# Down projection of eleven of sixteen tiles as seven half-by-half block products instead of eight, with the sums formed on GpSimd

**Trace summary.** One profiled execution on the slowest core, in us unless ns is written; L12 is line 12 of the kernel. 1 busy time (PEld: TensorE's weight loads), 2 busy tenths in 40 slices (PEclk: granted clock), 3 DMA queues, 4 the chain that ended last, 5 costly groups with the idle time before them and its releaser, 6 DMA issues.

```text
span 2488.3 us, 40504 instructions; the slowest of 8 cores (2479.7 to 2488.3 us)
## 1 busy us (share of the span) xinstructions
PE 2444.3 (98%) x12140; PEld 1136.1 (46%) x12140; DVE 1975.1 (79%) x3267; ACT 1137.2 (46%) x1742; POOL 1290.3 (52%) x980
## 2 busy tenths in 40 slices
PE   8899999999999999999999999999999999999998
PEld 3345444444444444444444444444444444444453
DVE  5877797887969788796978879788897978889713
ACT  2553461634626264462625437263552625346270
POOL 5764283663917357281644828265381735638160
PEclk9999999999999999999999999999999999999999
DMA  9779599744747465474745547474564746545452
GB/s 180 188 146 204 168 223 258 220 171 171 219 144 233 151 209 179 170 220 153 228 153 182 200 161 229 152 221 163 174 206 149 241 153 207 180 161 199 143 178 103
DMA packets 78823, 459.66 MB, mean 185 GB/s; under 512 B 10865, under 2 KB 13169, under 8 KB 31761
## 3 DMA queue, kind: packets, MB, share of 16 engines
q1 hardware_dynamic: 61378, 380.42, 44.9%
q0 software_dynamic: 17232, 76.65, 14.9%
HBM read 446.33 MB, written 55.82 MB: 202 GB/s over the span
## 4 chain that ended last, share of the span: by engine, by line
PE 93%; DMA 3%; POOL 1%; issue 1%; DVE 1%; ACT 1%; DVEq 0%; ACTq 0%; POOLq 0%; SPq 0%
PE bank L444 33%; PE bank L462 33%; PE bank L313 13%; PE bank L407 8%; PE bank L494 2%; DMA sb_wring<-wblk 2%; PE bank L422 1%; DMA sb_wring<-wscr 1%; PE bank L352 1%; PE bank L477 1%; DMA wscr<-sb_wring 1%; POOL sb_acc L1422 0%; PE bank L340 0%; POOL sb_xrt L1506 0%; POOL sb_xrt L1504 0%
## 5 line engine op out<-in xcount | busy, mean ns | idle before, releaser
L996 DVE SCALAR_TENSOR_TENSOR bank<-sb_vext,sb_params,bank 128x512 f32<-128x512 f32 x1740 | 1154.4, 750 | 0.0
L444 PE MATMUL bank<-sb_hT,sb_wring 128*128 128x512 bf16 x3904 | 847.7, 379 | 1.2 <-DMA sb_wring<-wblk 1.2
L462 PE MATMUL bank<-sb_wring,sb_rb 128*128 128x512 bf16 x3808 | 827.9, 379 | 4.3 <-DMA sb_wring<-wscr 4.3
L444 PEld LDWEIGHTS bank<-sb_hT,sb_wring 128*128 128x128 bf16 x3904 | 381.9, 98 | 461.9 <-issue 3.9
L462 PEld LDWEIGHTS bank<-sb_wring,sb_rb 128*128 128x128 bf16 x3808 | 372.1, 98 | 452.6 <-issue 5.2
L1483 POOL TENSOR_TENSOR sb_stat<-sb_stat,sb_mhalf 128x1 f32<-128x1 f32 (+1 forms) x65 | 37.8, 581 | 745.7 <-DVE sb_stat L1208 745.7
L802 ACT ACTIVATE sb_rtmp<-bank 128x512 f32<-128x512 f32 (+1 forms) x525 | 307.3, 585 | 207.5 <-PE bank L444 203.7
L812 ACT ACTIVATE sb_rb<-sb_rtmp 128x512 bf16<-128x512 f32 (+1 forms) x524 | 325.0, 620 | 48.5 <-ACT sb_rtmp L802 0.7
L313 PE MATMUL bank<-sb_xT,sb_wring 128*128 128x512 bf16 x1440 | 326.4, 382 | 0.0
L704 ACT ACTIVATE sb_tmp<-sb_acc 128x512 f32<-128x512 f32 x64 | 38.2, 621 | 568.3 <-DVE sb_acc L1001 567.7
L1195 DVE TENSOR_TENSOR sb_xrt<-bank,sb_xrt 128x512 f32<-128x512 f32 x128 | 88.1, 688 | 260.3 <-PE bank L462 247.9
(11 more groups left out here) (168 smaller groups left out, 1967.4 us busy)
## 6 DMA issues: line engine op xcount, KB each, us to landing
sb_wring<-wscr SPq DMA_DIRECT2D x305, 1024.0 KB, 4.9
sb_xrt<-xp SPq DMA_DIRECT2D x64, 512.0 KB, 12.3
yp<-sb_xrt POOLq DMA_DIRECT2D x60, 512.0 KB, 5.3
sb_wring<-wblk POOLq DMA_DIRECT2D x21, 1024.0 KB, 16.9
wscr<-sb_wring SPq DMA_DIRECT2D x18, 1024.0 KB, 13.9
sb_xT<-xpt POOLq DMA_DIRECT2D x15, 1024.0 KB, 13.7
sb_xrt<-wblk POOLq DMA_DIRECT2D x4, 1024.0 KB, 15.0
wscr<-sb_xrt SPq DMA_DIRECT2D x3, 1024.0 KB, 8.6
```

What stands on the lines that cost most here:

```text
L444: mm = pe.e.matmul(out, w[:, k, i * 128:(i + 1) * 128], HT(t)[:, k, 0:T], start=k == 0, stop=k == 7)
L462: mm = pe.e.matmul(o[0:n, :], rb[:, m, c * 128:(c + 1) * 128], w[:, k, :], start=qd == 0 and k == 0, stop=qd == 3 and k == 7)
L996: dve.e.scalar_tensor_tensor(out=o[:], in0=src, scalar=wk, in1=o[:], op0=ALU.mult, op1=ALU.add).then_inc(s_tap.h, s_tap.tick((t, c, k)))
```

**Timings so far.**

- times, three runs: 2494.34, 2489.71, 2854.99 us (median 2494.34)
- profiled execution, slowest core: 2488.3 us span (other cores 2479.7 to 2487.3)
- TensorE busy: 98%, 12140 matmuls; granted clock 0.99
- VectorE / ScalarE / GpSimd busy: 79% / 46% / 52%
- matmul of up (L444), down (L462): x3904, x3808
- chain that ended last: PE 93%, DMA 3%, others 1% or less
- reload of a weight block from scratch: x305, 1024 KB, 4.9 us from issue to landing
- cast load of a weight block (GpSimd's queue): x21, 1024 KB, 16.9 us
- GpSimd, 128x1024 f32 tensor_tensor (L1495): 2362 ns
- TensorE, us in the up / down projection of the tile at 765 us: 55 of 55 / 56 of 56
- DMA in the same two stretches: 230 GB/s, 0.75 busy / 151 GB/s, 0.42 busy

**Computes.**

```python
D_MODEL, SEQ, D_FF = 1024, 8192, 4096        # batch 8, one stream per core
def trunk_layer(x, ...):
    z = x @ w_in + b_in                        # 1024 -> 1536: u | a | g, 512 each
    v = a * jax.nn.sigmoid(g)
    mix = jnp.concatenate([pool_mixer(u_ext, ...), conv_mixer(v_ext, ...)], axis=-1)
    h = layer_norm(DN_ALPHA * x + mix @ w_out + b_out, ln1_g, ln1_b)
    f = jnp.square(jax.nn.relu(h @ w_up)) @ w_down      # 1024 -> 4096 -> 1024
    y = layer_norm(DN_ALPHA * h + f, ln2_g, ln2_b)
# pool_mixer: trailing means over 2/4/8/16 frames minus the frame, one 128x128 map per group
# conv_mixer: causal depthwise convolution of width 31, LayerNorm over 512 channels, silu
```

**Patch.** Tiles 4 to 14 (eleven tiles) compute the down projection by a seven-product scheme of the Strassen-Winograd kind. The 512 tokens are split into two halves, the 4096 rows of the weights in two and the 1024 columns in two; each product is one 256-token half (or sum of halves) by a 2048x512 block (or sum of blocks): 32 matmuls, two weight blocks of 1 MB. `s_dn` tick (t, "w", 2p+q, r) is product p, row block q, token chunk r. Four sums of hidden halves are made by GpSimd in every such tile (`pool_hidden`, 16 instructions over 128x1024 bf16 elements), a shared product is added on GpSimd after ScalarE has copied it (`act_prod1`, `pool_shared`), and VectorE adds the products into the rows (seven small functions). The eight blocks of sums of weights are made once, in 16 pieces spread over tiles 1 to 4 (5, 5, 5 and 1), on GpSimd: two loads of 512 KB of f32, four tensor_tensor of 128x512, two casting stores to the scratch tensor. Such a tile reads 14 down blocks instead of 8. The staging space of the pieces is half of `acc` and half of `mix`, which the next tile's last taps and silu write too.

```diff
+SEQ7 = (13, 14, 15, 16, 23, 24, 25, 26, 21, 22, 27, 28, 19, 20)
+NSCR = 29
+W0 = 4
+PIECES = {1: range(0, 5), 2: range(5, 10), 3: range(10, 15), 4: range(15, 16)}
+def seven(t, n_ptiles):
+    return t != "s" and W0 <= t < n_ptiles - 1
...
-        out += [(i, b) for b in range(5, NBLK)]
+        out += [(i, b) for b in range(5, 13)]
+        out += [(i, b) for b in (range(NBLK, NBLK + 14) if seven(i, n_ptiles) else range(13, NBLK))]
...
-    wscr = dt("wscr", [NBLK, 128, 4096], "Internal", BF16)
+    wscr = dt("wscr", [NSCR, 128, 4096], "Internal", BF16)
...
+        s3 = [mix[:, 4:8, :].rearrange("p a n -> p (a n)").rearrange("p (a n) -> p a n", a=8),
+              acc[:].rearrange("p a n -> p (a n)").bitcast(BF16)[:, 2048:4096].rearrange("p (a n) -> p a n", a=8)]
+        stage = [acc[:, 2, :], acc[:, 3, :], mixf[:, 1024:1536], mixf[:, 1536:2048]]
+        hTf = hT[:].rearrange("p a n -> p (a n)").bitcast(F32)
+        prod1 = [hTf[:, 0:512], hTf[:, 512:1024]]
...
+        s_tl = [ev(f"w_sums_in{k}", 16) for k in range(2)]
+        s_ts = [ev(f"w_sums_out{k}", 16) for k in range(2)]
+        s_tc = ev("w_sums")
+        s_s1, s_s2, s_s3, s_s4 = (ev(f"hidden_sum{k}") for k in (1, 2, 3, 4))
+        s_p1, s_yw, s_yp = ev("prod1_copied"), ev("y_products"), ev("y_shared")
...
+        wino = lambda t: seven(t, n_ptiles)
...
+            if b >= NBLK:
+                return s_dn, (p, "w", b - NBLK, 1)
...
+        def rb_read(t, mc):
+            return (t, "w", 12 + mc // 8 % 2, 1) if wino(t) else (t, 1, mc // 8, 3)
...
                         pe.wait_ge(s_rb, (t, m))
                     mm = pe.e.matmul(o[0:n, :], rb[:, m, c * 128:(c + 1) * 128], w[:, k, :], start=qd == 0 and k == 0, stop=qd == 3 and k == 7)
                 mm.then_inc(s_dn.h, s_dn.tick((t, h, qd, c)))
+        def pe_product(t, p):
+            frees = ((s_y1, (t, 0)), None, (s_yw, (t, "d")), (s_yw, (t, "b2")), (s_y1, (t, 1)), None, None)[p]
+            own = ("a", "a", "d", "b", "c", "b", "c")[p]
+            half = (0, 0, 1, 0, 1, 0, 0)[p]
+            lo = (0, 16, 16, None, 0, 0, 16)[p]
+            for q in range(2):
+                e = (t, NBLK + 2 * p + q)
+                w = ring[slot[e]].rearrange("p (a n) -> p a n", a=8)
+                wait_block(e)
+                for r in range(2):
+                    if q == 0:
+                        if frees:
+                            o, freed = BK.take(("w" + own, t, r), (frees[0], frees[1] + (r,)))
+                            if freed:
+                                pe.wait_ge(*freed)
+                        elif p == 1:
+                            pe.wait_ge(s_p1, (t, r))
+                        elif p == 5:
+                            pe.wait_ge(s_yw, (t, "b1", r))
+                        else:
+                            pe.wait_ge(s_yw, (t, "c1", r))
+                    if r == 0:
+                        if p == 3:
+                            pe.wait_ge(s_s3, (t, 2 * q + 1))
+                        elif p == 4:
+                            pe.wait_ge(s_s1, (t, 2 * q + 1))
+                        elif p == 5:
+                            pe.wait_ge(s_s2, (t, 2 * q + 1))
+                        elif p == 6:
+                            pe.wait_ge(s_s4, (t, 2 * q + 1))
+                    o = BK.of["w" + own, t, r]
+                    for k in range(8):
+                        if p == 3:
+                            a = s3[q][:, k, r * 128:r * 128 + 128]
+                        else:
+                            m = lo + 8 * q + k
+                            if p < 3 and r == 0:
+                                pe.wait_ge(s_rb, (t, m))
+                            a = rb[:, m, half * 256 + r * 128:half * 256 + r * 128 + 128]
+                        mm = pe.e.matmul(o[:], a, w[:, k, :], start=frees is not None and q + k == 0, stop=q == 1 and k == 7,
+                                         skip_group_check=frees is None)
+                    mm.then_inc(s_dn.h, s_dn.tick((t, "w", 2 * p + q, r)))
+        def pe_down_seven(t, nx):
+            for p in range(7):
+                pe_product(t, p)
+                if p == 4:
+                    pe_stats(nx)
         def pe_up_half(t, j, half, e):
...
+                if wino(i):
+                    pe_down_seven(i, nx)
+                    continue
...
+            if before(t) is not None and wino(t - 1):
+                act.wait_ge(s_dn, (t - 1, "w", 7, 1))
+            if not smp(t) and t - 1 in PIECES:
+                act.wait_ge(s_ts[1], PIECES[t - 1][-1])
...
+            if wino(t - 1):
+                act.wait_ge(s_yp, (t - 1, 1))
...
+        def act_prod1(t, r):
+            act.wait_ge(s_dn, (t, "w", 1, r))
+            act.e.copy(out=prod1[r], in_=BK.of["wa", t, r][:]).then_inc(s_p1.h, s_p1.tick((t, r)))
...
+            if before(t) is not None and wino(t - 1):
+                act.wait_ge(s_yp, (t - 1, 1))
...
-                act.wait_ge(s_dn, (t - 1, 1, mc // 8, 3))
+                act.wait_ge(s_dn, rb_read(t - 1, mc))
...
-                act.wait_ge(s_dn, (t - 1, 1, 0, 3))
+                act.wait_ge(s_dn, rb_read(t - 1, 0))
...
+                if wino(i):
+                    act_prod1(i, 0)
+                    act_prod1(i, 1)
...
+                            if c > 1 and wino(t - 1):
+                                dve.wait_ge(s_dn, (t - 1, "w", 7, 1))
+                            if c > 1 and t - 1 in PIECES:
+                                dve.wait_ge(s_ts[0], PIECES[t - 1][-1])
...
+            if wino(t - 1):
+                dve.wait_ge(s_yp, (t - 1, 1))
...
+            if before(t) is not None and wino(t - 1):
+                dve.wait_ge(s_yp, (t - 1, 1))
...
+        def dve_first_cols(t, r):
+            x = xrow(t, r)
+            dve.wait_ge(s_h, (t, r))
+            dve.wait_ge(s_dn, (t, "w", 3, r))
+            dve.e.tensor_tensor(out=x[:, 0:512], in0=BK.of["wa", t, r][:], in1=x[:, 0:512],
+                                op=ALU.add).then_inc(s_y1.h, s_y1.tick((t, 0, r)))
+        def dve_prod4(t, r):
+            x = xrow(t, 2 + r)
+            dve.wait_ge(s_h, (t, 2 + r))
+            dve.wait_ge(s_dn, (t, "w", 5, r))
+            dve.e.tensor_tensor(out=x[:, 0:512], in0=BK.of["wd", t, r][:], in1=x[:, 0:512],
+                                op=ALU.add).then_inc(s_yw.h, s_yw.tick((t, "d", r)))
+        def dve_prod7(t, r):
+            x = xrow(t, r)
+            dve.wait_ge(s_h, (t, r))
+            dve.wait_ge(s_dn, (t, "w", 7, r))
+            dve.e.scalar_tensor_tensor(out=x[:, 512:1024], in0=BK.of["wb", t, r][:], scalar=-1.0, in1=x[:, 512:1024], op0=ALU.mult,
+                                       op1=ALU.add).then_inc(s_yw.h, s_yw.tick((t, "b1", r)))
+        def dve_prod5(t, r):
+            x = xrow(t, 2 + r)
+            dve.wait_ge(s_h, (t, 2 + r))
+            dve.wait_ge(s_dn, (t, "w", 9, r))
+            dve.e.tensor_tensor(out=x[:, 512:1024], in0=BK.of["wc", t, r][:], in1=x[:, 512:1024],
+                                op=ALU.add).then_inc(s_yw.h, s_yw.tick((t, "c1", r)))
+        def dve_shared(t, r):
+            dve.wait_ge(s_p1, (t, r))
+            dve.wait_ge(s_dn, (t, "w", 11, r))
+            dve.e.tensor_tensor(out=prod1[r], in0=BK.of["wb", t, r][:], in1=prod1[r],
+                                op=ALU.add).then_inc(s_yw.h, s_yw.tick((t, "b2", r)))
+        def dve_last_cols(t, r):
+            x = xrow(t, r)
+            dve.wait_ge(s_yp, (t, r, 0))
+            dve.wait_ge(s_dn, (t, "w", 13, r))
+            dve.e.tensor_tensor(out=x[:, 512:1024], in0=BK.of["wc", t, r][:], in1=x[:, 512:1024],
+                                op=ALU.add).then_inc(s_y1.h, s_y1.tick((t, 1, r)))
...
-            dve.wait_ge(s_y1, (t, h, c))
+            if wino(t) and c > 1:
+                dve.wait_ge(s_yp, (t, c - 2))
+            else:
+                dve.wait_ge(s_y1, (t, h, c))
...
-                if i > 0:
+                if i > 0 and wino(i - 1):
+                    for r in range(2):
+                        dve_last_cols(i - 1, r)
+                        dve_bn2(i - 1, 1, r)
+                        dve_var2(i - 1, r)
+                    for c in (2, 3):
+                        dve_bn2(i - 1, 0, c)
+                        dve_bn2(i - 1, 1, c)
+                        dve_var2(i - 1, c)
+                    for c in range(4):
+                        dve_nmean2(i - 1, c)
+                elif i > 0:
...
+                if wino(i):
+                    step(taps, 5)
+                    for r in range(2):
+                        dve_first_cols(i, r)
+                        dve_bn2(i, 0, r)
+                    step(taps, 5)
+                    for r in range(2):
+                        dve_prod4(i, r)
+                    step(taps, 200)
+                    for r in range(2):
+                        dve_prod7(i, r)
+                    dve_sums(nx)
+                    for r in range(2):
+                        dve_prod5(i, r)
```

(99 more changed lines are left out.)

**Estimate beforehand.** The prediction took TensorE to bound the kernel, its down projection running without a gap. It summed 2490 - 76 + 5 + 20 + 16 = 2455 us and leaned to 2450 because some waits overlap, range 2422 to 2488 us.

**After the run.** Change in run time: +8.6%.

The changed kernel is slower: the ratio to the kernel before is 1.086, 95% interval 1.084 to 1.089. The profiled execution has a span of 2708.8 us (before 2488.3).

The account below looks back on a forecast made before the run.

Parts of the forecast that it names:

- some 41 us lost to new waits: Whole kernel: charges of 5 us for VectorE, 20 us for tile 1 and 16 us for tiles 2 and 3.
- 36 us for the set-up of the weight sums: Tiles 1 to 3: sixteen pieces hold GpSimd's queue; 20 us in tile 1, 8 us each in tiles 2 and 3.
- 5 us for VectorE in the eleven tiles: Seven-product tiles: earlier statistics matmuls, last taps waiting for product four, shared add delaying row sums; 0.5 us per tile.
- cast loads of weights that come late: Tile 1: two pieces ahead of the next cast load push it by about 16 us; 20 us charged.
- the store of the last piece: Tiles 2 and 3: the last tap waits for it, past 865 instead of 858; 8 us each.
- the waits that it named: Set-up: pieces of about 5 us plus waits for their transfers hold GpSimd's queue; those waits got no figure.
- taps that come late: Seven-product tiles: the last taps, at 858.15 before, must wait for product four; within the 0.5 us per tile.
- the shared addition: GpSimd in seven-product tiles: adds 7 us and delays the row sums; within the 0.5 us per tile.
- The saving: Down projection on TensorE: 32 matmuls fewer in each of eleven tiles at 0.217 us, 76 us.
- 2.5 assumed: GpSimd's 16 hidden sums per tile: about 2.5 us each, 40 us, assuming bf16 costs what f32 does.
- the strongest way to the other side: Eleven tiles: undeliverable weights or doubled bf16 sums cost 10 us or more each, about 2560 us; slower by over 2%: 0.08.

**Why the prediction was wrong.**

The prediction was 2450 us (2422 to 2488): 76 us saved by 352 matmuls less, and some 41 us lost to new waits. The kernel took 2705 to 2710 us, 8.6% more than before, because what the change adds in waits and slower stretches costs about 290 us and not 41. The step that failed is the price of those waits: 36 us for the set-up of the weight sums, which cost about 170 us, and 5 us for VectorE in the eleven tiles with seven products, which cost some 100.

**The main cause: the pieces that sum the weight blocks hold GpSimd's queue in tiles 1 to 3.** By the starts of the statistics matmuls, one pair in each tile, these three tiles lost 65.5, 48.6 and 55.8 us, 169.8 us in all. Two kernels that differ in the pieces alone, both with GpSimd's addition of the bias row cut from 1024 to 8 columns, took 2662.3 us with them and 2497.1 us without (medians): 165 us. Without them the products read plain weight blocks of the same size, so the traffic of weights stayed.

The prediction had named this set-up as the dear part and put 36 us on it, 20 for tile 1 and 8 each for tiles 2 and 3, which is too small by a factor of 4.7. In tile 1 it had the path right, cast loads of weights that come late, but it let one of them be late by two pieces; five were late, and TensorE waited 59 us for them. (Of the two waits of before that it took for late cast loads, only the one of 1.24 us was for a cast load; the one of 2.98 us was for a reload from scratch.) In tiles 2 and 3 it had the path wrong: it let the last taps wait 8 us for the store of the last piece. They waited 2.38 and 1.73 us for it. What came late was the rows of h that GpSimd scales and shifts: VectorE stood 32.40 and 38.12 us at a stretch for them, and TensorE then 40.7 us for banks that VectorE had not emptied and 26.32 and 26.89 us for the statistics.

What the sum missed is what a piece takes of a queue that works in order. It counted the four additions, 5 us, and gave no figure for the waits that it named. In the trace of tiles 1 to 3 GpSimd stood 72.9 us for pieces to arrive and 30.7 us before it could load the next (up to 19.26 and 14.10 us at once), 45 us went into issuing the 60 transfers at 0.75 us each, and 76 us into the additions: 225 us, where the kernel before had some 42 us of idle time in a tile. With only the additions left out, the three tiles got back 77.5 us and the whole kernel 67 us, so the transfers and their issue carry the larger part.

**The second cause: VectorE is kept out by GpSimd.** The prediction charged 0.5 us per tile in the eleven tiles, 5 us in all, for taps that come late and for the shared addition; that GpSimd's new work would hold VectorE's sums was no term of it. These are operations with both inputs in SBUF, 0.68 us each before. In the changed kernel the first of them takes 9.36 us, until GpSimd's additions are over (median of all tiles 9.1 us), and TensorE waits 7 to 8 us for the statistics in most of the eleven tiles, 82.5 us in all: more than the 76 us that the 352 matmuls give. It also lengthened the first sum to 6.76 and 6.66 us in tiles 2 and 3, so some of the loss there is of this kind. The direct evidence is in the eight-product kernel: there, with no other part of the change, GpSimd's additions of the bias row moved onto the sums made it 3.2% slower (80 us for ten tiles). And it needs no particular operation: with the additions put ahead of the bf16 hidden sums, the sum of VectorE took 9.70 us beside those. By the Trainium skill, "SBUF — State Buffer", section "Who interferes with whom", a VectorE instruction with two SBUF inputs contends with a GpSimd instruction that reads SBUF, and one with at most one SBUF input, outside the modes that use two ports, does not. The traces agree on both: the taps, with one input in SBUF and one in PSUM, kept their 0.75 us (mean 748 ns after, 750 before) beside the same GpSimd work. By the same page of the Trainium skill, section "SBUF: two separate sides", the one of the two that starts first has the shared ports for the whole instruction, and the other is blocked. Here one sum of VectorE waited 28.21 us, through twelve further GpSimd operations: the wait did not end with one instruction, and on that the measurement decides. The sign stood in the trace of before, where a VectorE operation on 128x1 with two SBUF inputs, 0.16 us when nothing is in its way, took 2.24 us beside a GpSimd addition (VectorE, then GpSimd):
```profile
899.76 2.24 DVE L1151 SCALAR_TENSOR_TENSOR sb_stat<-sb_stat 128x1 f32<-128x1 f32 x1 [0.69 <-POOL sb_stat L1477]
```
```profile
899.62 2.36 POOL L1504 TENSOR_TENSOR sb_xrt<-sb_xrt,sb_row 128x1024 f32<-128x1024 f32 x1
```
The prediction did not read it so.

**A smaller term that was not there: the clock after a wait.** In the tile read for it (statistics at 2098.44), TensorE stood for 8 us; its granted clock was 0.80 in the wait and 0.89 in the 16 us after it, and 1.00 in the rest of the tile. In finer stretches it was 1.00, which is 2.4 GHz, until 2094, then 0.50, which is 1.2 GHz, from 2096 to 2100.5, and 1.00 again from 2102.5: it fell while TensorE was idle, and came back after it had worked again. The 64 matmuls behind the statistics took 14.9 to 16.5 us in place of 13.98, and the two statistics matmuls 1.0 in place of 0.4: close to 2 us per tile, some 20 us in eleven tiles.

**What held.** The saving was sized rightly: the down projection of such a tile does 224 matmuls at 0.216 us, and with no pieces and the bias row additions cut to 8 columns the kernel was 3.5% faster than before on its chip, and 74 us faster on the four cores whose clock was alike with both kernels. The hidden sums took 2.1 us each (2.5 assumed) and were done 30 us after the down projection began, ahead of the products that want them, but for tile 4, where the last piece made them late and TensorE waited 4 us for them. The weight stream, 295 GB/s in the first five products in place of 157, made no wait in a tile with seven products; the strongest way to the other side that the prediction named, weights or hidden sums too slow, did not happen.

The sum on the two profiled executions: 169.8 us in tiles 1 to 3, 82.5 us of waits for the statistics, about 20 us of lower clock, 11 us more of waits for transposed rows, 4 us for hidden sums in tile 4, less 76 us, is 211 us of the 220.5 us between the spans. Some 9 us are not assigned.

**What to carry to other kernels.**

Before work is given to an idle engine, look at what the neighbour on its SBUF port does in that time, not only at the idle share: GpSimd was 52% busy and 42 us of each tile were free, but VectorE's two-input sums on the critical path needed GpSimd quiet, and 8 us in each tile ate a saving of 7. A row whose busy time is many times its usual mean, and which ends as an operation of the other engine ends, is a hidden wait. A one-time set-up on an in-order queue costs its transfers and their issue as well as its arithmetic, and should not stand ahead of loads that TensorE is waiting for.

**What the runs showed of the hardware.**

VectorE's operation with two SBUF inputs can be held through a whole run of GpSimd operations: 9.36 us for four, and 28.21 us for twelve and the rest of one. But in the eight-product kernel with the additions moved, where GpSimd's run began 0.4 us before VectorE's, the two took turns, one GpSimd operation for each sum (2.55 to 2.84 us). The changed kernel has that form too, in tile 4: six sums in turn took 2.42 to 2.60 us each beside bf16 hidden sums, and four of those took 10.13 us for 8.37. What decides between the two forms is open; it was not tried. A GpSimd addition of 128x1024 takes 2.1 us in bf16 and 2.3 to 2.4 us in f32. Two chips differ: the same kernel before took 2583 to 2601 us at clocks of 0.94 to 0.97 on one and 2486 to 2507 us at 0.98 to 0.99 on the other. A time on one is not to be compared with a time on the other, and the length of a wait between engines shifts too: VectorE's sum took 0.68 us on both, and only TensorE's clock was seen to differ.
